# Gate row and latent queries moved into the first recurrence tiles, and a logits tile computed in column halves

### What does this kernel compute?

```python
shift, scale, gate = jnp.split(jax.nn.silu(c) @ ada_w + ada_b, 3, axis=-1)
h = rms_norm(x, pre_gain) * (1.0 + scale[:, None, :]) + shift[:, None, :]
hc = rms_norm(xc, pre_gain) * (1.0 + scale_c) + shift_c
p_a, p_b, p_c = jnp.split(h @ w_in, cuts, axis=-1)        # gdn, mla, diff
pc_a, pc_b, pc_c = jnp.split(hc @ w_in, cuts, axis=-1)
# gdn: conv over tokens, silu, l2 norm of q and k, gates from the logits, chunked recurrence
qkv = jax.nn.silu(centred_depthwise_conv(qkv, conv_w))
beta = jax.nn.sigmoid(b_logit)
g = -jnp.exp(a_log) * jax.nn.softplus(a_logit + dt_bias)
# mla: latent queries and keys, with a rotated part
q = (rms_norm(c_q, q_gain) @ w_uq).reshape(B, T, MLA_HEADS, MLA_NOPE + MLA_ROPE)
kv = (rms_norm(c_kv, kv_gain) @ w_ukv)
...
y = jnp.concatenate([out_a, out_b, out_c], axis=-1) @ w_out
x = x + gate[:, None, :] * rms_norm(y, post_gain)
```

### What does the change do?

- `misc` is computed in column halves: the products with even k write output rows 0 to 63, those with odd k rows 64 to 127, each with 64 columns of weights. The host places the logits at rows 0 and 96 and the rotary key at rows 32 and 64; ScalarE copies one part of each, and VectorE adds the other (`misc_sum`).
- The order of the rest tiles is `misc, ckv, cq, cq, ...` instead of `misc, cq, cq, ckv, ...`.
- The gate row's products are issued between the pieces of the first gdn tile, the latent queries behind it, and their rotation and the gate row's broadcast behind the second tile. VectorE does its part of the rotation after the first convolution.
- In the step of a q tile, ScalarE reads the small products before it copies the tile out.
- After the last tile, fills 0 and 1 stand before the first row values, and fill 2 before the second.

```diff
-REST_TILES = ["misc", "cq", "cq", "ckv", "dq", "dq", "za", "za"]
+REST_TILES = ["misc", "ckv", "cq", "cq", "dq", "dq", "za", "za"]
...
+                    if TILES[i] == "misc":
+                        half = slice(64 * (k % 2), 64 * (k % 2) + 64)
+                        last = nc.tensor.matmul(ps[half, 3 * parity + bank, at:at + w],
+                                                w_ring[:, i % W_RING, k * P + half.start:k * P + half.stop],
+                                                hT[:, k, s:s + w], start=(k < 2), stop=(k >= KD - 2))
+                        continue
...
-            for j in range(REST_STEPS):
+            for j in range(NR):
...
-                if j == AFTER_AUX2:
+            def gate_modulation(n):
+                if n == 0:
                     wait_read2(pe, len(AUX2) - 1)
                     wait_read2(pe, len(AUX2) - 2)
                     modulate(2)
-                if j == AFTER_AUX2 + 1:
+                if n == 1:
                     turn_mod(2)
-                if j == AFTER_AUX2 + 2:
+
+            def latent_queries(n):
+                if n == 1:
                     pe.wait_ge(sm["mod_add"], 3)
                     pe.wait_ge(sm["n_done"], 3)
...
-                if j == AFTER_AUX2 + 3:
+                if n == 2:
                     pe.wait_ge(sm["mq_ev"], 1)
...
-                if j == AFTER_AUX2 + 4:
+                if n == 2:
                     pe.wait_ge(sm["diag_done"], 1)
                     pe.wait_ge(sm["mq_t"], 1)
...
-            pe.wait_ge(sm["GP_done"], 1)
...
                     project(pe, NR - 1 + i, bank_of(i), sm["in_mm"],
-                            (lambda n, i=i: small_products(i, n)) if GDN_TILES[i] in "kv" else None)
-                if i == NG:
-                    row_values(0)
-                if i == NG + 1:
-                    fill(2)
-                small_products(i, 2)
+                            (lambda n, i=i: small_products(i, n)) if i > 2 and GDN_TILES[i] in "kv" else
+                            gate_modulation if i == 1 else None)
+                latent_queries(i)
+                if i == 3:
+                    pe.wait_ge(sm["GP_done"], 1)
                 if i == NG:
                     fill(0)
                     fill(1)
+                    row_values(0)
+                small_products(i, 2)
+                if i == NG:
+                    fill(2)
                     row_values(1)
...
+                    if kind == "misc":
+
+                        for to, at in ((0, 96), (KR0, 32)):
+                            A(misc[to:to + 32, 0:LAT], ps[at:at + 32, b:b + 2, :], ACT.Copy)
+                            op = A(misc[to:to + 32, LAT:TOK], ps[at:at + 32, b + 2, 0:CTX], ACT.Copy)
...
                 if i == NG:
-                    read_products(i, 2)
                     read_fill(0)
                     read_fill(1)
-                if i == NG + 1:
-                    read_fill(2)
+                    read_products(i, 2)
                 if not short:
                     tanh_half(i - 1)
                 read_products(i, 0)
                 read_products(i, 1)
+                if short:
+                    read_products(i, 2)
                 if 1 <= i < NG:
                     tile_out(i)
+                latent_queries_out(i)
                 if short:
                     tanh_half(i - 1)
-                if i != NG:
+                if i == NG:
+                    read_fill(2)
+                elif not short:
                     read_products(i, 2)
...
+                if j == 0:
+                    dve.wait_ge(sm["c_evac"], 1)
+                    for part in (slice(0, 32), rows):
+                        V.tensor_tensor(misc[part, 0:LAT], misc[part, 0:LAT],
+                                        ps[part, 0:2, :].rearrange("p a b -> p (a b)"), ALU.add
+                                        ).then_inc(sm["misc_sum"], 1)
...
+            gate_row()
             for i in range(NG + 1):
...
                 if 1 <= i < NG:
                     convolve(i)
+                latent_queries_turned(i)
                 if i >= 2 and short:
                     silu(i - 1)
```

More of the change, by code:

```diff
@@ L439, in hybrid_block @@
         yst = sb("yst", [P, 4])
-        names = """cols_in const_in masks_in rope_in uq_in uv_in x_in0 x_in1 x_in2 ada_in00 ada_in01 ada_in10 ada_in11
+        names = """misc_sum cols_in const_in masks_in rope_in uq_in uv_in x_in0 x_in1 x_in2 ada_in00 ada_in01 ada_in10 ada_in11
             ada_in20 ada_in21 w_in0 w_in1 w_in2 setup c_exp c_step ada_mm row_read mod_turn mod_add
@@ L530, in nth @@
             return REST_TILES[:j].count(REST_TILES[j])
-        NORM_AT = REST_TILES.index("ckv") + 2
+        LAST_LATENT = max(j for j, k in enumerate(REST_TILES) if k in ("cq", "ckv"))
+        NORM_AT = LAST_LATENT + 2
         AUX2 = []
@@ L544, in hybrid_block @@
         AFTER_AUX2 = max(e[4] for e in AUX2) + 1
-        REST_STEPS = max(NR, AFTER_AUX2 + 4) + 1
+        assert AFTER_AUX2 <= NR
         def by_act(e):
@@ L798, in _ @@
                             pe.wait_ge(sm["c_evac"], CT.index(j - 2) + 1)
+                        if REST_TILES[j - 2] == "misc":
+                            pe.wait_ge(sm["misc_sum"], 4)
                     project(pe, j, j % 2, sm["in2_mm"])
@@ L900, in small_products @@
                         for c in range(NT):
+                            if c == 0:
+                                pe.wait_ge(sm["misc_sum"], 4)
                             last = tr(ps[:, bank, 16 * c:16 * c + 16], misc[0:16, c * P:(c + 1) * P],
@@ L1283, in _ @@
                            "dq": lambda: dq[:, i, :]}[kind]()
-                    if kind in OWN_ONLY:
+                    if kind == "misc":
+                        for to, at in ((0, 96), (KR0, 32)):
+                            A(misc[to:to + 32, 0:LAT], ps[at:at + 32, b:b + 2, :], ACT.Copy)
+                            op = A(misc[to:to + 32, LAT:TOK], ps[at:at + 32, b + 2, 0:CTX], ACT.Copy)
+                    elif kind in OWN_ONLY:
                         op = A(dst, ps[:, b, 0:P], ACT.Copy, scale=DIFF_SCALE if kind == "dq" else 1.0)
@@ L1299, in _, with latent_queries_out @@
                     A(kv_rn, kv_rn, ACT.Exp, scale=-0.5).then_inc(sm["n_exp"], 1)
-                if j == AFTER_AUX2:
-                    rows_out(2)
-                if j == AFTER_AUX2 + 2:
+            rows_out(2)
+            def latent_queries_out(i):
+                if i == 1:
                     act.wait_ge(sm["mq_mm"], 1)
@@ L1305, in _ @@
                       scale=MLA_SCALE).then_inc(sm["mq_ev"], 1)
-            act.wait_ge(sm["gp_mm"], 1)
-            A(GP[:, :], ps[:, 6:8, :], ACT.Copy).then_inc(sm["GP_done"], 1)
+                if i == 2:
+                    act.wait_ge(sm["gp_mm"], 1)
+                    A(GP[:, :], ps[:, 6:8, :], ACT.Copy).then_inc(sm["GP_done"], 1)
             def tanh_half(t):
@@ L1603, in z_dest @@
                 return {"za": za, "zb": mixT[:, H:H + 2, :], "dz": mixT[:, H + 2:, :]}[REST_TILES[j]][:, nth(j), :]
-            for j in range(REST_STEPS):
+            for j in range(NR):
+                if j == 0:
[4 more added lines that the diff above has]
+                                        ).then_inc(sm["misc_sum"], 1)
+                        V.tensor_tensor(misc[part, LAT:TOK], misc[part, LAT:TOK], ps[part, 2, 0:CTX], ALU.add
+                                        ).then_inc(sm["misc_sum"], 1)
                 if j == NORM_AT + 1:
@@ L1630, in _, with latent_queries_turned @@
                                         ALU.mult).then_inc(sm["aux2_read"], 1)
-                if j == AFTER_AUX2 + 1:
-                    gate_row()
-                if j == AFTER_AUX2 + 3:
+            def latent_queries_turned(i):
+                if i == 1:
                     own = slice(OWN_AT, OWN_AT + P)
@@ L2110, in _ @@
                 if j == NORM_AT - 1:
-                    pool.wait_ge(sm["c_evac"], CT.index(REST_TILES.index("ckv")) + 1)
+                    pool.wait_ge(sm["c_evac"], CT.index(LAST_LATENT) + 1)
                     for k in range(2):
@@ L2349, in column_order @@
     misc = np.full(P, -1)
-    misc[0:16] = np.arange(4 * QK_COLS, gdn)
-    misc[KR0:KR0 + MLA_ROPE] = a + Q_RANK + KV_RANK + np.arange(MLA_ROPE)
+    for at in (0, 3 * 32):
+        misc[at:at + 16] = np.arange(4 * QK_COLS, gdn)
+    for at in (32, KR0):
+        misc[at:at + MLA_ROPE] = a + Q_RANK + KV_RANK + np.arange(MLA_ROPE)
     za = 3 * QK_COLS + np.arange(QK_COLS)
```

### Where does the old version spend its time?

How to read it: one execution, slowest core, us unless ns; L and a number is a source line. 1 busy time by engine, 2 the same in 40 slices (tenths; PEclk the granted TensorE clock), 3 DMA queues, 4 the chain that set the end, 5 groups by cost and what they waited for, 6 DMA issues and landing times. The chain is left out here.

```text
span 632.8 us, 6614 instructions; the slowest of 8 cores (628.4 to 632.8 us)
## 1 busy us (share of the span) xinstructions
PE 532.2 (84%) x2532; PEld 360.0 (57%) x2532; DVE 331.6 (52%) x609; ACT 194.2 (31%) x353; POOL 169.0 (27%) x138
## 2 busy tenths in 40 slices
PE   0497999789998869999499999975966999979895
PEld 0452556335644435545288965575955667747762
DVE  0643001314447283666534669973995455577762
ACT  2734105100433552342328631122000334233321
POOL 0000002100013030330006324997774441221300
PEclk9998999999999799999889999986997999989999
DMA  8997733202102020011505022048100020210100
GB/s 238 330 322 238 262 94 100 66 1 66 46 21 66 1 67 24 10 33 34 179 21 183 2 87 80 0 134 271 62 1 0 2 67 1 99 69 33 34 1 34
DMA packets 9871, 53.49 MB, mean 85 GB/s; under 512 B 1104, under 2 KB 1488, under 8 KB 8304
## 3 DMA queue, kind: packets, MB, share of 16 engines
q1 hardware_dynamic: 9840, 53.07, 26.2%
HBM read 47.30 MB, written 5.77 MB: 84 GB/s over the span
## 5 line engine op out<-in xcount | busy, mean ns | idle before, releaser
L745 PE MATMUL ps<-arena 128*128 128x512 f32 (+4 forms) x640 | 202.2, 473 | 3.4 <-DVE arena L1566 2.1
L745 PEld LDWEIGHTS ps<-arena 128*128 128x128 f32 x640 | 110.1, 193 | 85.7 <-issue 75.8
L1781 DVE SCALAR_TENSOR_TENSOR arena<-arena,cols 128x1312 f32<-128x1312 f32 (+1 forms) x48 | 61.9, 1290 | 1.7
L733 PE MATMUL ps<-const,arena 128*128 128x128 f32 (+1 forms) x88 | 15.8, 340 | 24.8 <-DVE arena L1524 22.9
L927 PE MATMUL ps<-arena 128*128 128x256 f32 x160 | 36.2, 380 | 0.0
L937 PE MATMUL ps<-arena 128*128 128x512 f32 (+1 forms) x96 | 35.2, 523 | 0.0
L1746 DVE TENSOR_TENSOR arena<-ps,cols 128x2 f32<-128x2 f32 x8 | 1.3, 159 | 62.4 <-PE ps L745 62.4
L927 PEld LDWEIGHTS ps<-arena 128*128 128x128 f32 x160 | 29.9, 192 | 3.7
L2288 POOL TENSOR_TENSOR arena<-arena,gates 128x512 f32<-128x512 f32 x11 | 14.7, 1337 | 57.5 <-DVE arena L1964 55.1
L986 PE MATMUL ps<-arena 128*128 128x128 f32 x112 | 18.2, 313 | 14.0 <-POOL arena L2250 14.0
L733 PEld LDWEIGHTS ps<-const,arena 128*128 128x128 f32 (+1 forms) x88 | 13.6, 178 | 27.4 <-issue 26.7
(11 more groups left out here) (283 smaller groups left out, 962.9 us busy)
## 6 DMA issues: line engine op xcount, KB each, us to landing
arena<-in_w_in SPq DMA_DIRECT2D x30, 512.0 KB, 4.4
arena<-in_ada_w SPq DMA_DIRECT2D x6, 2048.0 KB, 25.3
arena<-in_x SPq DMA_DIRECT2D x9, 512.0 KB, 10.3
arena<-in_w_out SPq DMA_DIRECT2D x8, 512.0 KB, 5.5
k_spill<-arena SPq DMA_DIRECT2D x1, 2560.0 KB, 10.6
v_spill<-arena SPq DMA_DIRECT2D x1, 2560.0 KB, 9.7
arena<-k_spill SPq DMA_DIRECT2D x1, 2560.0 KB, 11.5
arena<-v_spill SPq DMA_DIRECT2D x1, 2560.0 KB, 19.6
```

What stands on the lines that cost most here:

```text
L733: last = nc.tensor.transpose(ps[:, 4 + q % 4, at:at + r], xin[0:r, t, k * P:(k + 1) * P], ident[0:r, 0:r])
L745: last = nc.tensor.matmul(ps[:, 3 * parity + bank, at:at + w], w_ring[:, i % W_RING, k * P:(k + 1) * P], hT[:, k, s:s + w], start=(k == 0) ...
L1781: op = V.scalar_tensor_tensor(out=dst[:, 0:n], in0=src[:, j:j + n], scalar=wj, in1=dst[:, 0:n], op0=ALU.mult, op1=ALU.add)
```

### What were the times without the change?

| what | us |
|---|---|
| median of 3 runs | 662.37 (638.38 to 676.01) |
| the profiled execution, its time | 634.35 |
| its span, slowest core (core 5) | 632.8 |
| TensorE busy (matmul) | 532.2 (84%) |
| VectorE busy | 331.6 (52%) |
| ScalarE busy | 194.2 (31%) |
| GpSimd busy | 169.0 (27%) |

### Faster or slower?

Slower: a run takes 2.4% more time than it did.

| | us |
|---|---|
| changed kernel, median of 4 executions | 652.73 (652.28 to 655.87) |
| kernel before, median of 4 beside it | 650.38 (636.14 to 676.01) |
| ratio after / before, 95% interval | 1.0236 (1.0191 to 1.0281) |
| cores at full granted clock, before (core 0 to 7 of the profile) | 628.4 to 632.8 |
| cores with no 0.81 stretch, after (cores 2, 3, 6, 7) | 607.7 to 612.2 |

The ratio leaves out executions that were judged disturbed. It must be read with care: all four executions of the changed kernel had cores at a lowered clock, while the two of the kernel before at 636.14 and 638.38 us are those nearest its cores at full clock. By medians the two kernels are 0.4% apart, and neither number shows that one of them is slower.

A forecast was written before the change was run, and what follows sets the result against it. TensorE was taken to bound the kernel from 58.67 to 303 us; 7.5 + 15.1 + 7.3 = 29.9 us led from 634.35 to about 605. With 2 us off for new waits and the spread, 610 us was likeliest, range 599 to 638.

The forecast's parts named there:

- Logits tile in column halves: TensorE's logits tile: alternating column halves should cut it from 17.6 to 8.8 us; 7.5 us counted as won.
- Late read of the small products: Three TensorE waits for ScalarE's late read, 12.3 us, should go, with 2.8 us of slower pieces behind: 15.1 us.
- Fills in the wait for the gates: In the 9.6 us wait before the first row values, two fills of 7.27 us now stand: 7.3 us won.
- Gate row and latent queries: Six waits of 6.94 us, against a new wait of about 4.4 us for VectorE's rotation before the broadcast: counted 0.
- the last one, from the sum to the time: From 634.35 to about 605 us; 2 us off the gain, spread of 638.38 to 676.01 lifting the median: likeliest 610.

### Why was the prediction wrong?

The prediction was 610 us (599 to 638) and faster with a chance of 0.93; the measured median was 652.73 us and the ratio 1.0236.

**Main cause.** In this measurement the changed kernel's slowest cores ran through two stretches of about 160 us at a granted clock of 0.81: the profiled execution's core 4 took 650.7 us with two, core 0 took 634.7 with one, core 2 took 609.1 with none. That is 41.6 us, against 21.5 us that the work itself became shorter (core 7: 629.2 to 607.7). The slowest core of all four executions had a mean clock of 0.874 to 0.880, which fits two stretches, while the two shortest executions of the kernel before, 636 and 638 us, were close to its cores at full clock. The ratio therefore tells how many stretches fell into these executions, and not what the change did to the work: measured again, the changed kernel and the kernel before had medians of 654.72 and 654.57 us on one chip, and of 637.07 and 672.74 on another.

**The sum of the terms.** It gave 29.9 us, 27.9 with 2 us taken off; at full clock 24.6 us had been won by the first product of the inverses (434.42 to 409.86 us) and 21.5 us at the end. By term, on core 7:
- Logits tile in column halves, 7.5 us: right. From its first product to ScalarE's start on it 18.9 us before (58.62 to 77.53) and 11.7 after (57.37 to 69.10), 7.2 us less. That products in two column halves run side by side was read from the modulation products of the kernel before (sixteen in 7.04 us, where eight of full width took 7.03) and held. The page "TensorEngine Tiling (Array Packing)" of the Trainium skill, section "When to Use Tiling", names two-fold column tiling for a left side of 64 columns; the trace agrees (18.9 to 11.7 us for the tile).
- Late read of the small products, 15.1 us for three waits and the half clock behind them: too high. The small product behind the third recurrence tile started 5.2 us earlier than before (168.51 to 163.35), the last piece of the last tile 15.9 us earlier (302.87 to 286.94), so this term brought 10.8. One wait of 3.76 us came back one product later, where ScalarE's reads stand behind a tanh and the gates' functions (197.6 to 205.6 us, 2.76 us of it waiting for VectorE). The piece after it took 5.74 us instead of 4.05 at half clock.
- Fills in the wait for the gates, 7.3 us: 8.6. The first key products started 24.6 us earlier (334.17 to 309.60), 15.9 of which was there already. The wait fell from 9.6 to 2.70 us, and the row values behind it ran at full clock (1.09 us instead of 1.97).
- Gate row and latent queries, 0 us: the new wait was foreseen at 4.4 us and measured 5.10, but the half clock behind it was not (3.75 us instead of 1.95 for the broadcast). The term cost 2.3 us: the rest tiles had ended 7.5 us earlier (112.00 to 104.52), and 5.2 were left behind the third tile.
- Some 3 us were given back behind the start of the inverses (24.6 to 21.5). The waits there are as long as before; twice, from 414 and from 457 us on, the products ran at half clock longer (behind a GpSimd wait of 3.45 us in both kernels, the first eight took 2.08 us instead of 1.16), and each time some 1.5 us were lost.

**The step that failed** is the last one, from the sum to the time. It took the profiled execution of 634.35 us, which has no lowered core (clocks of 0.956 to 0.964), as the base, and let the spread of the three times add 28 us at most. The slowest core without a stretch shows that the base and the sum were not far off: a span of 612.2 us, so a time near 614, against the 605 of the sum and the 610 forecast. What was missing is 41.6 us for two stretches. The sign was there: the three times before reached 676.01 us. Their cores are not on record, but elsewhere the kernel before took 636.7 to 641.2 us with no lowered core, 654 to 663 us with slowest cores at 0.905 to 0.918, and 672 to 673 us at 0.875 to 0.880. So 638.38, 662.37 and 676.01 fit none, one and two stretches, equally possible after the change, and 652 us was inside what the times of before allowed.

**What the wait has to do with it.** A core record is one core in one execution, and it is called lowered at a mean clock below 0.935. On one chip the two kernels with the wait and the broadcast behind it (the changed kernel with the late read put back, and the kernel before with the gate row and latent queries moved) had 30 of 32 and 26 of 32 core records lowered, with the stretch 4 to 7 us behind the return to full clock on all cores of both profiled executions; with the broadcast in the third tile and no wait it was 10 of 32, with the whole move undone 12 of 32, and 28 of 56 for the kernel before. Paired on another chip it was 46 of 56 with the wait and 26 of 64 without. So the moved broadcast, with its wait, does add lowered cores; that is shown against the same kernel without the wait. It is not shown against the kernel before, which had 72 of 88 lowered on that last chip. The wait is neither needed (the kernel before has stretches, and on a third chip the changed kernel had one from 106 us on, ahead of the wait) nor enough: with the wait of 5.01 us and the broadcast one piece later, only 6 of 48 were lowered there, against 12 of 32 of the changed kernel and 28 of 104 of the kernel before. Nor was it enough on the four cores of the first profile that had the wait and no stretch. Whether it takes the broadcast's products at half clock right behind the wait, or whether the chips differ in this, stays open: that kernel was run on one chip only. Open too is why, by their clocks, the slowest cores had two stretches in all four executions of the first measurement, but three in two of the eleven later ones and one in the other nine. That denser products bring more stretches is contradicted on the first chip: the two densest kernels, without the wait, had 10 and 12 of 32 lowered and the looser kernel before 28 of 56; the kernel with the late read and its waits put back had the most.

### What carries over to other kernels?

Read the spread of the times of before together with the clock of each core: where executions of one kernel fall into groups some 15 to 25 us apart, forecast the time of the cores at full clock and the number of lowered stretches as two separate numbers, and compare kernels core by core at equal clock. Before work is moved into a dense stage, look at what it then queues behind: here the broadcast came to stand behind a convolution of 7.35 us on VectorE (0.90 and 6.45). Moving it one piece of products later was worth 6.5 us on the cores at full clock of one chip (medians 609.3 and 602.7) and left fewer cores lowered.

### What did the runs show of the hardware?

- The granted clock has a level of 0.81 between 1.2 and 2.4 GHz. A stretch at it lasts about 160 us (152 to 313 us and 334 to 494 us on core 4 of the changed kernel, 106 to 266 and 113 to 272 us in two executions on another chip) and three of these four ended with TensorE fully busy before and after. What sets it off stays open. The page "TensorE: Matmul & The Clock Gate" of the Trainium skill, section "Seeing it yourself", tells of a peak-current limiter that takes the whole die to 13/16 of the clock and holds it there while the load lasts. The level agrees (0.81); whether it is the same mechanism no run shows. The rest does not agree: cores 0 and 1 were lowered while cores 2 and 3 of the same die stayed at 0.963 and 0.960, and the stretches ended under load.
- Cores are lowered in pairs, 0 and 1, 2 and 3, 4 and 5, 6 and 7, in all 76 executions whose cores are listed: in the first profile of the changed kernel 0 and 1 at 0.917 and 0.914, 4 and 5 at 0.879 and 0.885, the rest at 0.960 to 0.965.
- One stretch cost 25.6 us of 609, less than the 30 us that 19% of 160 us would be. Part of the difference is a wait that is gone at the lower clock: a 512-column piece took 8.58 us on core 4 instead of 7.03, but the wait of 3.76 us that core 7 had at 206 us is not there, and the piece behind it took 4.90 us instead of 5.74.
